# Fifteen gathered dots of each layer: products by GpSimd, sums by ScalarE, and earlier places for the gathered operations

## What was changed

Of the early dots, those with k % 3 == 1 are split: GpSimd multiplies the gathered row by the token's row in place, and ScalarE sums it by an activation with an accumulated output. There are 15 of them in each layer. The early places are moved: 75 of the 78 operations are now done by label `n` (63 before) and all 78 by `h0`, so that 3 stand ahead of the first head of the selection and none between the later heads.

```diff
 EARLY = [dict(zip(LABELS, counts)) for counts in (
-    (0, 4, 9, 13, 15, 18, 25, 31, 32, 36, 36, 39, 42, 45, 48, 51, 54, 58, 63, 69, 72, 75, 78),
-    (4, 8, 12, 16, 18, 20, 26, 31, 32, 36, 36, 39, 42, 45, 48, 51, 54, 58, 63, 69, 72, 75, 78))]
+    (0, 5, 11, 16, 18, 22, 30, 37, 38, 42, 42, 46, 50, 54, 58, 62, 66, 70, 75, 78, 78, 78, 78),
+    (4, 9, 14, 19, 21, 24, 31, 37, 38, 42, 42, 46, 50, 54, 58, 62, 66, 70, 75, 78, 78, 78, 78))]
...
+BY_TWO = [u * TOPK + k for kind, u, k in map(gathered_op, range(QE)) if kind == "dot" and k % 3 == 1]
+def one_engine_dots(n):
+    return n - sum(m < n for m in BY_TWO)
+def two_engine_dots(n):
+    return sum(m < n for m in BY_TWO)
...
                     def gathered_gelu(q):                          # ScalarE
                         kind, u, k = gathered_op(q)
+                        n = u * TOPK + k
+                        if kind == "dot" and n in BY_TWO:
+                            act.wait_ge(s_dot, one_engine_dots(u * TOPK + 1))
+                            act.wait_ge(s_mul, two_engine_dots(n + 1))
+                            act.activation(u_ring[U_PLACE[n]], u_ring[U_PLACE[n]], ACT.Identity, accum_out=act_c[:, k:k + 1]).then_inc(s_sum, 1)
                         if kind == "dot" and k == TOPK - 1:
-                            act.wait_ge(s_dot, (u + 1) * TOPK)
+                            act.wait_ge(s_dot, one_engine_dots((u + 1) * TOPK))
+                            act.wait_ge(s_sum, two_engine_dots((u + 1) * TOPK))
...
-                            dot(u, k)                              # VectorE
+                            if u * TOPK + k not in BY_TWO:
+                                dot(u, k)
...
                         if past is not None:                       # GpSimd, u_row
-                            pool.wait_ge(s_dot, past + 1)
+                            if past in BY_TWO:
+                                pool.wait_ge(s_sum, two_engine_dots(past + 1))
+                            else:
+                                pool.wait_ge(s_dot, one_engine_dots(past + 1))
...
-                            ask("u", n + 1 + depth)                # GpSimd, rows_behind
+                            ask("u", n + depth if n in BY_TWO else n + 1 + depth)
                             if u == 0 and k % 4 == 3:
                                 ask("v", k // 4 + 1)
+                            if n in BY_TWO:
+                                if u == 0:
+                                    pool.wait_ge(s_ca, ca("rows_natural", 1))
+                                pool.wait_ge(s_gu[U_PLACE[n]], landed(U_PLACE, l, n))
+                                at = u_ring[U_PLACE[n]]
+                                pool.tensor_tensor(at, at, (row_c, row_p, row_3)[UNIT[u][0]], ALU.mult).then_inc(s_mul, 1)
```

More of the change, by code:

```diff
@@ L452, in build @@
             s_dot = sem("dots_done")
+            s_mul = sem("rows_multiplied_by_gpsimd")
+            s_sum = sem("products_summed_by_scalar")
             s_act = sem("gathered_gelus")
@@ L2573, in _ @@
                     gathered_sums(2)
-                    dve.wait_ge(s_dot, UNITS * TOPK)
+                    dve.wait_ge(s_dot, one_engine_dots(UNITS * TOPK))
                     dve.wait_ge(s_fin, 1)
```

## The program it belongs to

```python
def block(args):
    tb, ib, gb = args                      # tokens, expert indices (8 heads x 16), gates
    act = jax.nn.gelu(jnp.einsum('td,thkd->thk', tb, expert_u[ib]))
    return jnp.einsum('thk,thkd->td', gb * act, expert_v[ib])
```

## The kernel as it stood

| | before |
|---|---|
| median of 3 runs | 3611.08 us (3610.11 to 3613.07) |
| span of the profiled execution | 3606.4 us |
| TensorE busy | 3467.6 us (96%) |
| VectorE busy | 2692.2 us (75%) |
| GpSimd busy | 1927.1 us (53%) |
| ScalarE busy | 592.6 us (16%) |
| chain that ended last | PE 40%, DVE 5%, POOL 1% of the span |

### Its profile

One profiled execution on the slowest core, in us unless ns is written; L12 is line 12 of the kernel. 1 busy time (PEld: TensorE's weight loads), 2 busy tenths in 40 slices (PEclk: granted clock), 3 DMA queues, 4 the chain that ended last, 5 costly groups with the idle time before them and its releaser, 6 DMA issues. The chain is left out here.

```text
span 3606.4 us, 46196 instructions
## 1 busy us (share of the span) xinstructions
PE 3467.6 (96%) x15864; PEld 2452.1 (68%) x15864; DVE 2692.2 (75%) x5792; ACT 592.6 (16%) x1241; POOL 1927.1 (53%) x1697
## 2 busy tenths in 40 slices
PE   7899999899999999999999999989999999999998
PEld 4454557777777777777765544677777777777776
DVE  3555989988787767667667888998878776766667
ACT  4212221620000000000032123135000000000001
POOL 0022635876756665566410363487766566566663
PEclk8999999999999999999999999989999999999999
DMA  9787774599999999999977486648999999999997
GB/s 367 246 316 268 269 250 158 168 353 409 410 410 399 410 410 409 409 410 409 403 245 222 161 280 230 205 136 296 410 410 409 410 410 409 410 410 410 410 410 293
DMA packets 447122, 1213.27 MB, mean 336 GB/s; under 512 B 36288, under 2 KB 165360, under 8 KB 446208
## 3 DMA queue, kind: packets, MB, share of 16 engines
q0 software_dynamic: 184320, 671.17, 47.6%
q1 hardware_dynamic: 258080, 535.06, 40.3%
q10 hardware_dynamic: 4576, 5.37, 0.4%
HBM read 1168.26 MB, written 42.55 MB: 336 GB/s over the span
## 5 line engine op out<-in xcount | busy, mean ns | idle before, releaser
L1286 PE MATMUL ps<-arena 128*128 128x320 f32 x4032 | 1130.5, 433 | 10.5 <-DMA arena<-in_peer_ut 9.2
L2669 POOL DMA_INDIRECT arena<-in_peer_u,arena x640 | 790.5, 1235 | 594.3 <-DVE act_c L2188 371.8
L2679 POOL DMA_INDIRECT arena<-in_peer_v,arena x640 | 740.1, 1156 | 541.2 <-DVE arena L2205 403.4
L1286 PEld LDWEIGHTS ps<-arena 128*128 128x128 f32 x4032 | 760.8, 191 | 292.3 <-issue 14.1
L2205 DVE SCALAR_TENSOR_TENSOR arena<-arena,wact 128x1024 f32<-128x1024 f32 x640 | 825.1, 1289 | 128.1 <-DMA arena<-in_peer_v,arena 123.4
L2188 DVE CUSTOM_DVE_ANT_0 arena<-arena 128x1024 f32<-128x1024 f32 x640 | 789.5, 1238 | 110.3 <-DMA arena<-in_peer_u,arena 107.5
L1299 PEld LDWEIGHTS ps<-arena 128*128 128x128 f32 x4096 | 679.7, 190 | 122.5 <-issue 122.5
L1299 PE MATMUL ps<-arena 128*128 128x192 f32 x4096 | 707.5, 326 | 0.0
L1294 PE MATMUL ps<-arena 128*128 128x512 f32 x1024 | 481.2, 592 | 0.0
L1687 ACT ACTIVATE arena<-ps 128x320 f32<-128x320 f32 x256 | 111.5, 436 | 1759.3 <-PE ps L1286 1759.2
L2515 DVE TENSOR_TENSOR arena<-arena 128x280 f32<-128x280 f32 x256 | 115.2, 450 | 365.9 <-PE ps L1299 354.8
(11 more groups left out here) (380 smaller groups left out, 2948.3 us busy)
## 6 DMA issues: line engine op xcount, KB each, us to landing
arena<-in_peer_ut SPq DMA_DIRECT2D x256, 512.0 KB, 6.8
arena<-in_peer_v SPq DMA_DIRECT2D x256, 512.0 KB, 7.4
arena<-in_w_mod SPq DMA_DIRECT2D x48, 1024.0 KB, 10.4
arena<-in_w_in SPq DMA_DIRECT2D x48, 1024.0 KB, 7.9
arena<-in_peer_wq SPq DMA_DIRECT2D x48, 1024.0 KB, 6.7
arena<-expert_gates SPq DMA_DIRECT2D x64, 560.0 KB, 8.8
expert_gates<-arena SPq DMA_DIRECT2D x12, 2560.0 KB, 9.6
arena<-in_w_out SPq DMA_DIRECT2D x16, 1024.0 KB, 9.0
```

The source lines that it names most:

```text
L1286: last = pe.matmul(bank(6 + par, 0, NX), u_s[par][:, k, :], h_d[:, k, X0:ND], start=(k == 0), stop=(k == KD - 1))
L2669: pool.indirect_dma_start(out=u_ring[U_PLACE[n]], out_offset=None, in_=io["peer_u"][:, :], in_offset=bass.IndirectOffsetOnAxis(ap=rows_at( ...
L2679: pool.indirect_dma_start(out=v_ring[V_PLACE[n]], out_offset=None, in_=io["peer_v"][:, :], in_offset=bass.IndirectOffsetOnAxis(ap=rows_at( ...
```

## A guess before measuring

TensorE, busy 96% of the span, does the necessary work; its waits for VectorE's chain can change. Per layer 13 - 3.6 - 4.2 = 5.2 us slower, some 10 us for both: 3621 us, range 3594 to 3648.

## Timing with the edit

The kernel now needs 3.4% more time.

| | before | after |
|---|---|---|
| median | 3612.07 us (3610.11 to 3613.24, 4 runs) | 3732.54 us (3730.83 to 3734.59, 4 runs) |
| ratio | | 1.0336 (95% interval 1.0324 to 1.0349) |
| span of the profiled execution | 3606.4 us | 3729.7 us |

What follows compares the result with a forecast made beforehand.

Steps and rivals of the forecast that it cites:

- ScalarE's waits: ScalarE waits for GpSimd's products between its copies out of PSUM; later rows and copies feared, no size given.
- Half of the stalls beside products: Ahead of the selection, fifteen VectorE stalls of 1.73 us beside GpSimd's products, 26 us a layer; 13 us reach the path.
- Three operations fewer for VectorE ahead of the selection: VectorE has 60 operations in place of 63 ahead of the selection, 3.6 us less a layer.
- The gain in the selection: Heads 39.16 us apart over three heads come down to TensorE's 34.98 us, gaining 4.2 us a layer.
- The counter-case: Products fall where VectorE idles or works from PSUM, row queue keeps up: 7.8 us a layer gained, 3595 us.

## Looking back

### Why the prediction was right in its direction and wrong in its size and its path

The forecast was 3621 us, in a range from 3594 to 3648; measured were 3732.5, 120.5 us above the kernel before where 10 were expected. The direction came out as forecast, but not for the reason that was priced: the forecast's only cost was VectorE stalled beside GpSimd's products, 26 us a layer of which half was to reach the path, and in the changed kernel VectorE is busy only some 10 us a layer longer for those products.

**The main cause.** The fifteen products of a layer stand in GpSimd's stream among the asks for rows, and ScalarE, which works in order, stands before each product with copies out of PSUM and exponentials behind it. With the products left out the changed kernel took 3625.5 us, so 107 us of the loss of 120.5 hang on them. Three steps lead from the one to the other. With the sums left out, but the products kept, it took 3666.0 us; these 40 us are put down to the products beside VectorE and in front of the asks, which is argued and not measured alone, since the sums went out in the same step. With ScalarE made to wait for each product again, but to do next to nothing then, it took 3711.4 us: 45 us are ScalarE's standing, the largest share that a run shows by itself. The last 21 us, to 3732.5, go with the sums' own time and the return of the buffers through them, not parted. In the trace of the changed kernel ScalarE stands 194.4 us before products in all, and TensorE up to 12.5 us at a time before a copy that ScalarE had not come to.

**ScalarE's waits were named and given no price.** This is the step that failed. The prediction said that ScalarE now waits for products between its copies and that late rows and late copies are "to be feared as well", and then left them out of the sum. In their place the runs showed 45 us for ScalarE's standing alone, where the whole sum came to 10. The trace of before had the means for a price. ScalarE had little to do, 24.71 us busy in the 88.0 of projections and chunk states, but TensorE works into two PSUM banks there in turn, and before the change ScalarE stood ready for these copies, one every 7.76 us:

```profile
2074.32 0.60 ACT L1499 ACTIVATE arena<-ps 128x512 f32<-128x512 f32 x1 [6.64 <-PE ps L1024]
...
2082.08 0.60 ACT L1499 ACTIVATE arena<-ps 128x512 f32<-128x512 f32 x1 [4.83 <-PE ps L1024]
...
2089.84 0.60 ACT L1499 ACTIVATE arena<-ps 128x512 f32<-128x512 f32 x1 [4.83 <-PE ps L1024]
```

And the loop could be added up: GpSimd's product of 2.36 us, ScalarE's sum of about 1 (an activation of this shape took 1.06), and four asks at 0.94 us with 0.30 between them make over 8 us. Measured are 9.18 us a turn, for three dots that took VectorE less than 4 us, with the asks running beside them. At two of the places between these copies ScalarE has two products to wait for, two turns, and so couldn't keep the pace of 7.76 us.

**Half of the stalls beside products.** The prediction took 1.73 us a product, and let half of 26 us a layer reach the path. In the changed kernel VectorE's busy time is 19.7 us longer than with the products left out, 0.66 us a product, presumably because VectorE, idle for 62 of the 134.6 us of the stage of projections and chunk states, often had nothing to do beside them; this priced term was too large and not too small. Only with the sums left out, where ScalarE no longer slows the rest, does it come near the forecast: 45.5 us, 1.5 a product, and that kernel took some 20 us a layer more than the one without products. Whether all of those 20 us are stalls or part of them late rows is open. A dot that takes 1.22 us alone took 3.70, and ended 1.09 us after the product it ran beside. The Trainium skill, on the page "SBUF — State Buffer", section "SBUF: two separate sides", says that VectorE and GpSimd share a pair of ports as an exclusive lock, which the one that starts first has for its whole instruction while the other blocks. The trace agrees on the blocking; on the order it doesn't, as far as its starts can be trusted, for that dot is recorded 0.25 us ahead of the product.

**Three operations fewer for VectorE ahead of the selection.** They were credited with 3.6 us a layer, and no run shows that credit. With the new places and every dot on VectorE the kernel took 3632.4 us, 22.6 us more than before, and with the fifteen dots taken from VectorE but not multiplied by anyone, so that it has the forecast's 60 operations there, the kernel still took 15.7 us more. So VectorE's count ahead of the selection isn't all that bounds those stages; which of the rows, ScalarE's places and the order makes up the rest was not separated.

**The gain in the selection.** 4.2 us a layer were forecast, on the ground that VectorE, relieved, would wait for TensorE. That mechanism is right: VectorE now waits 1.76 us or more for scores ahead of each of the first four heads. The size was too large, 1.4 us in the changed kernel and 2.4 with the places alone. TensorE delivers the scores of these heads each 12.5 us and not each 11.66, since transposes of other rows (1.04 us) stand between its groups of products; the forecast had counted the groups alone.

**The counter-case**, that the products fall where VectorE is idle and the queue of rows keeps up, came true in part in its first half, by the 0.66 us a product, and failed on the second. In the stage of projections and chunk states, GpSimd's products and asks make up 52.6% of the chain that ended last, and VectorE stood up to 4.3 us at a time for a row.

### What to carry to other kernels

Before a piece of work is spread over two more engines, add up the loop that it closes, with every instruction that stands between in each in-order stream: here product, sum and four asks, 9.18 us for three dots, where four dots and their five asks had run side by side in about 8. An engine that is busy for 17% of the time can still be the wrong one to make wait, if what stands behind the wait in its stream is what TensorE needs next; price that hold by what stands behind it. A risk that the prediction names should be given a number, even a rough one, before the sum is closed.

### What the runs showed of the hardware that was not expected

A wait costs TensorE more than its length. The same sixteen multiplications took 7.03 us without a gap before them, 8.80 us after one of 4.65 us, and 9.85 us after one of 9.44; the mean granted clock in these three stretches was 1.00, 0.81 and 0.72. In the stage of projections and chunk states it fell from 0.99 to 0.86, a mixture of the two levels, 2.4 GHz and 1.2 GHz. Over the kernel TensorE's busy time for the same 15,864 multiplications rose from 3467.6 to 3493.0 us, by 25.4 where the kernel lost 120.5.

What a GpSimd product costs VectorE depends on how much VectorE has to do beside it: 0.66 us of busy time each in the changed kernel, 1.5 us with ScalarE's sums left out, for the same thirty products.

A product of 1024 columns took GpSimd 2.36 us where VectorE's whole dot, product and sum, takes 1.22; both prices stood in the forecast. The Trainium skill's page "GPSIMD Engine Reference", section "Engine selection", advises against GpSimd for elementwise work on a tile and puts it at about half VectorE's speed for two inputs; these rows agree.
